# Attention stage of a hybrid encoder block: where the table sums and two of the six table evacuations of a block are made

**Profile.** The page is one execution under the profiler, slowest core; times in us unless marked ns, Lnnn a source line. Parts: engine busy times, 40 slices in busy tenths (PEclk is TensorE's granted clock), DMA queues, the critical chain, the costliest instruction groups (busy, mean ns, idle before and its releaser), DMA issues.

```text
span 1999.7 us, 30829 instructions; the slowest of 8 cores (1989.3 to 1999.7 us)
## 1 busy us (share of the span) xinstructions
PE 1824.3 (91%) x10280; PEld 918.3 (46%) x10280; DVE 927.9 (46%) x1548; ACT 681.8 (34%) x1178; POOL 379.1 (19%) x406
## 2 busy tenths in 40 slices
PE   4989777779898887999988799999999999999998
PEld 3656444435455453444434344444444444444443
DVE  4777688838787742465552123232322323232212
ACT  3644487757787751000102112121211212121111
POOL 1000333315454432242341000000000000000000
PEclk9999899989999999999999899999999999999999
DMA  8433522474453449576669921120202112020201
GB/s 199 156 121 96 116 90 101 139 171 136 134 174 115 135 125 237 169 210 212 211 162 202 163 74 53 43 85 22 96 11 87 41 43 85 27 90 11 85 1 53
DMA packets 99576, 223.77 MB, mean 112 GB/s; under 512 B 22944, under 2 KB 58272, under 8 KB 92704
## 3 DMA queue, kind: packets, MB, share of 16 engines
q1 hardware_dynamic: 66400, 169.88, 25.9%
q0 software_dynamic: 24480, 28.84, 10.2%
q10 hardware_dynamic: 8544, 23.07, 3.4%
HBM read 174.07 MB, written 76.01 MB: 125 GB/s over the span
## 4 chain that ended last, share of the span: by engine, by line
PE 75%; DVE 7%; issue 7%; DMA 5%; ACT 4%; another core or an unknown queue 1%; DVEq 0%; POOL 0%; SPq 0%; ACTq 0%; POOLq 0%
PE psum L719 15%; PE psum L705 15%; PE psum L700 15%; PE psum L575 9%; PE psum L653 5%; PE psum L639 4%; DVE arena L1115 2%; PE psum L390 2%; PE psum L625 1%; DMA arena<-w_out 1%; PE psum L362 1%; PE psum L532 1%; DMA x2s<-arena 1%; DMA arena<-w_in 1%; ACT L857 1%
## 5 line engine op out<-in xcount | busy, mean ns | idle before, releaser
L705 PE MATMUL psum<-arena 128*128 128x512 bf16 x1408 | 333.2, 380 | 3.9 <-DVE arena L1324 3.9
L700 PE MATMUL psum<-arena 128*128 128x512 bf16 x1408 | 333.7, 380 | 3.0 <-DMA arena<-w_fu 1.6
L1324 DVE TENSOR_TENSOR arena<-psum,arena 128x512 bf16<-128x512 f32 x176 | 121.5, 691 | 432.6 <-PE psum L705 416.5
L719 PE MATMUL psum<-arena 128*128 128x512 bf16 x1408 | 308.0, 381 | 12.9 <-DMA arena<-w_fd 12.9
L925 ACT ACTIVATE arena<-psum 128x512 f32<-128x512 f32 x176 | 105.0, 596 | 462.3 <-PE psum L700 455.8
L575 PE MATMUL psum<-arena 128*128 128x512 bf16 x1024 | 237.5, 385 | 21.9 <-ACT arena L857 17.7
L719 PEld LDWEIGHTS psum<-arena 128*128 128x128 bf16 x1408 | 138.1, 98 | 181.4 <-issue 16.9
L705 PEld LDWEIGHTS psum<-arena 128*128 128x128 bf16 x1408 | 137.8, 98 | 170.3 <-issue 4.6
L700 PEld LDWEIGHTS psum<-arena 128*128 128x128 bf16 x1408 | 136.8, 98 | 164.3 <-issue 6.3
L1430 POOL TENSOR_SCALAR arena<-arena 128x1 f32<-128x1 f32 x64 | 12.5, 195 | 886.1 <-ACT arena L933 554.0
L575 PEld LDWEIGHTS psum<-arena 128*128 128x128 bf16 x1024 | 99.4, 99 | 139.9 <-issue 37.4
(11 more groups left out here) (137 smaller groups left out, 2248.9 us busy)
## 6 DMA issues: line engine op xcount, KB each, us to landing
arena<-x SPq DMA_DIRECT2D x64, 512.0 KB, 4.4
arena<-x2s SPq DMA_DIRECT2D x64, 512.0 KB, 4.3
tabs<-arena SPq DMA_DIRECT2D x16, 1024.0 KB, 4.0
arena<-tabs SPq DMA_DIRECT2D x32, 512.0 KB
sgs<-arena ACTq DMA_DIRECT2D x16, 1024.0 KB, 5.5
arena<-sgs SPq DMA_DIRECT2D x16, 1024.0 KB, 10.2
x2s<-arena SPq DMA_DIRECT2D x32, 512.0 KB, 5.5
y<-arena SPq DMA_DIRECT2D x32, 512.0 KB, 2.6
```

Of the source, the lines that this page charges most:

```text
L700: ins = PE.matmul(bank(mo % 2), lhsT=wfg[mo // 4][:, k, ms], rhs=hh[:, k, :], start=k == 0, stop=k == 7)
L705: ins = PE.matmul(bank(2 + mo % 2), lhsT=wfu[mo // 4][:, k, ms], rhs=hh[:, k, :], start=k == 0, stop=k == 7)
L719: ins = PE.matmul(bank(4 + half), lhsT=aT[:, mo, sub * 128:(sub + 1) * 128], rhs=wfd[:, mo, half * 512:(half + 1) * 512], start=mo == 0, s ...
L1324: DV.tensor_tensor(out=aT[:, mo, :], in0=bank(2 + mo % 2), in1=sgf[mo % 2], op=ALU.mult).then_inc(aT_done, 1)
```

**Starting point.**

| | before |
|---|---|
| median of 3 runs | 2013.44 us (2011.28 to 2091.22) |
| profiled execution, its own time | 2000.73 us |
| its span, slowest core | 1999.7 us |
| PE busy | 1824.3 us (91%) |
| DVE busy | 927.9 us (46%) |
| ACT busy | 681.8 us (34%) |
| POOL busy | 379.1 us (19%) |
| 300 to 350 us, inside attention: PE / DVE / ACT / POOL busy | 38.45 / 41.54 / 39.93 / 18.95 us of 50 |

**Reference program.**

```python
h = rmsnorm(x); proj = h @ w_in             # q, k, v, u, g_attn, g_ssm
attn = windowed_gqa(rope(q), rope(k), v)    # band |i-j| <= 128, 8 heads, 2 kv heads
ssm = bidirectional_s5(u, ...)              # 32 groups x 16 channels, 64 complex states
merged = sigmoid(g_attn) * (attn @ w_attn_branch) + sigmoid(g_ssm) * (ssm @ w_ssm_branch)
x = x + merged @ w_out
x = x + (silu(h2 @ w_ffn_gate) * (h2 @ w_ffn_up)) @ w_ffn_down
return rmsnorm(x)

def s5_scan(...):   # one direction
    lam_bar = exp(lam * dt)
    b_bar = ((lam_bar - 1) / lam)[..., None] * (b_re + 1j * b_im)
    # h[t] = lam_bar * h[t-1] + b_bar @ u[t]; then y = Re(C h) + D u
```

**Modification.** Pool makes, behind its product, the sum of the part too; so VectorE's product is the one that is double-buffered now. The evacuations of pieces 4 and 5 of a block move from ScalarE to VectorE, behind the normalisation of step 4b+4, and the semaphore of the evacuations is split in two.

```diff
-        pa = view(R4 + 28928, [2, 16, 16], F32)
-        pb2 = [view(R4 + 30976 + i * 2048, [2, 16, 16], F32) for i in range(2)]
+        pb = view(R4 + 28928, [2, 16, 16], F32)
+        pa2 = [view(R4 + 30976 + i * 2048, [2, 16, 16], F32) for i in range(2)]
...
             def wt(b, e):
                 n = 6 * b + e
                 PE.wait_ge(tab_done, 4 * b + (2 if e < 4 else 4))
-                if n >= 2:
-                    PE.wait_ge(wev_done, n - 1)
+                if e >= 2:
+                    PE.wait_ge(wev_act, 4 * b + e - 1)
+                elif b >= 1:
+                    PE.wait_ge(wev_dve, 2 * b + e - 1)
...
# ScalarE
-                if o == 0 and b >= 1:
-                    w_evac(b - 1, 4)
-                    w_evac(b - 1, 5)
                 if o >= 2:
                     w_evac(b, 2 * o - 4)
                     w_evac(b, 2 * o - 3)
-            w_evac(15, 4)
-            w_evac(15, 5)
...
# VectorE
             def part(b, p):
                 n = 4 * b + p
-                ka, ca, _, _, dst = table_part(b, p)
-                if n >= 1:
-                    DV.wait_ge(tab_done, n)
-                tt(pa, ka, ca, ALU.mult).then_inc(pa_done, 1)
-                DV.wait_ge(pa_done, n + 1)
-                DV.wait_ge(pb_done, n + 1)
-                if b >= 2 and p == 0:
-                    DV.wait_ge(wt_done, 6 * (b - 1))
-                    DV.wait_ge(kw_done, b - 1)
-                if b >= 2 and p == 2:
+                ka, ca, _, _, _ = table_part(b, p)
+                if n >= 2:
+                    DV.wait_ge(tab_done, n - 1)
+                tt(pa2[n % 2], ka, ca, ALU.mult).then_inc(pa_done, 1)
+
+
+            def w_evac(b, e):
+                DV.wait_ge(wt_done, 6 * b + e + 1)
+                if b >= 2 and e == 4:
                     DV.wait_ge(tab_out[b % 2], 16 * (b // 2))
-                tt(dst.rearrange("p g (s h) -> p g s h", s=16), pa, pb2[n % 2], ALU.add).then_inc(tab_done, 1)
+                c0 = 1536 + (e - 4) * 256
+                DV.tensor_copy(out=stage[b % 2][:, :, c0:c0 + 256],
+                               in_=bank(6 + e % 2).rearrange("p (g c) -> p g c", g=2)).then_inc(wev_dve, 1)
...
+                if it >= 4 and it % 4 == 0:
+                    w_evac(it // 4 - 1, 4)
+                    w_evac(it // 4 - 1, 5)
                 if it + 2 < len(its):
                     part((it + 2) // 4, (it + 2) % 4)
+            w_evac(15, 4)
+            w_evac(15, 5)
...
# Pool
-                    if n >= 2:
-                        PL.wait_ge(tab_done, n - 1)
-                    PL.tensor_tensor(out=pb2[n % 2], in0=kb_, in1=cb, op=ALU.mult).then_inc(pb_done, 1)
+                    _, _, kb_, cb, dst = table_part(b, p)
+                    if n >= 1:
+                        PL.wait_ge(tab_done, n)
+                    PL.tensor_tensor(out=pb, in0=kb_, in1=cb, op=ALU.mult).then_inc(pb_done, 1)
+                    PL.wait_ge(pb_done, n + 1)
+                    PL.wait_ge(pa_done, n + 1)
+                    if b >= 2 and p == 0:
+                        PL.wait_ge(wt_done, 6 * (b - 1))
+                        PL.wait_ge(kw_done, b - 1)
+                    if b >= 2 and p == 2:
+                        PL.wait_ge(tab_out[b % 2], 16 * (b // 2))
+                    PL.tensor_tensor(out=dst.rearrange("p g (s h) -> p g s h", s=16), in0=pa2[n % 2], in1=pb, op=ALU.add).then_inc(tab_done, 1)
```

More of the change, by code:

```diff
@@ L255, in build @@
         pa_done, pb_done, tab_done = sem("pa_done"), sem("pb_done"), sem("tab_done")
-        wt_done, wev_done, kw_done, kev_done = sem("wt_done"), sem("wev_done"), sem("kw_done"), sem("kev_done")
+        wt_done, wev_act, wev_dve, kw_done, kev_done = (
+            sem("wt_done"), sem("wev_act"), sem("wev_dve"), sem("kw_done"), sem("kev_done"))
         tab_out = [sem("tab_out%d" % k) for k in range(2)]
@@ L584, in pe_scan @@
             PE.wait_ge(kev_done, 16)
-            PE.wait_ge(wev_done, 96)
+            PE.wait_ge(wev_act, 64)
+            PE.wait_ge(wev_dve, 32)
             PE.wait_ge(gz_done, 4)
@@ L807, in w_evac @@
                     A.wait_ge(tab_out[b % 2], 16 * (b // 2))
[L808 to L813, removed]
+                gi, kt = e // 2, e % 2
+                A.copy(out=stage[b % 2][:, gi, kt * 512:(kt + 1) * 512], in_=bank(6 + n % 2)).then_inc(wev_act, 1)
             A.wait_ge(QT_done, NT)
@@ L1371, in pool_program @@
                     n = 4 * b + p
-                    _, _, kb_, cb, _ = table_part(b, p)
-                    if n >= 2:
-                        PL.wait_ge(tab_done, n - 1)
-                    PL.tensor_tensor(out=pb2[n % 2], in0=kb_, in1=cb, op=ALU.mult).then_inc(pb_done, 1)
+                    _, _, kb_, cb, dst = table_part(b, p)
[10 more added lines that the diff above has]
+                    PL.tensor_tensor(out=dst.rearrange("p g (s h) -> p g s h", s=16), in0=pa2[n % 2], in1=pb, op=ALU.add).then_inc(tab_done, 1)
             PL.wait_ge(score_done, len(score_no))
@@ L1510, in store_tab @@
                 SP.wait_ge(tab_done, 4 * (b + 1))
-                SP.wait_ge(wev_done, 6 * (b + 1))
+                SP.wait_ge(wev_act, 4 * (b + 1))
+                SP.wait_ge(wev_dve, 2 * (b + 1))
                 SP.dma_start(out=tab_d[b], in_=stage[b % 2]).then_inc(tab_out[b % 2], 16)
```

**Predicted.** VectorE was taken to bound the attention stage at 11.26 us per block, with Pool the new limit near 10.4 us; 0.85 us x 16 blocks gives 14 us, so 2000 us predicted, range 1983 to 2015 us.

**After the run.** Slower: a run takes 1.4% more time than it did.

| | before | after |
|---|---|---|
| median of the runs | 2013.44 us (3 runs, before the change was timed) | 2040.56 us (4 runs) |
| ratio after / before | | 1.014, 95% interval 1.0107 to 1.0173 |
| profiled execution, its own time | 2000.73 us | 2037.67 us |
| its span, slowest core | 1999.7 us | 2036.6 us |
| core 0: first to last Pool product, start to start | 227.0 to 401.3: 174.3 us | 227.4 to 428.8: 201.4 us |

What follows compares the result with a forecast made beforehand.

Steps and rivals of the forecast that it cites:

- What bounds the stage before: Attention stage: VectorE sets the pace at 11.26 us per block of four steps, 16 blocks, about 180 us of the run.
- Pool as the new limit: Attention stage after the change: Pool, inheriting the sums, limits it near 10.4 us per block; VectorE alone would need about 9.0.
- The size of Pool's chain: Pool's product, wait, sum, wait per part: 1.06 + 1.27 us and two 0.17 us gaps, up to 2.67 us.
- The expected gain: Attention stage: 0.85 us per block x 16 = 14 us saved, little of it lost behind the stage.
- The other side: Pool and VectorE slow each other on f32 tiles: sum 1.5 us, product 1.2 us, block 12.2 us, kernel near 2028 us.

**Why the prediction was wrong.**

**What bounds the stage before.** Right. The prediction said that VectorE sets the pace, at 11.26 us per block of four parts. With the two evacuations alone moved to VectorE, and nothing else, the kernel took 1.0082 times as long (1.0061 to 1.0103). In the middle of the stage 16 of Pool's products, four blocks, took 45.0 to 45.4 us on core 0, 11.3 us per block.

**Pool as the new limit.** Right. The chain that ended last holds 9% Pool and 2% VectorE in the changed kernel; on core 0 VectorE waits 36.0 us and TensorE 53.8 us of 180 us for Pool's sums.

**The size of Pool's chain.** This is the step that failed, and it turned the sign. The prediction took a part as product 1.06 + sum 1.27 us and two gaps of 0.17 us, at most 2.67 us or 10.7 us per block, and settled near 10.4 us. Measured on core 0 (201.4 us / 63): 3.20 us per part, 12.8 us per block. That is 0.60 us per part over the 2.60 us it settled on. The term that was wrong is the product: 1.50 us on average (1.57 at the median) instead of 1.06, which is 0.44 of the 0.60. The sum was right within 0.02 us (1.29), the two gaps took 0.41 us instead of 0.34, and the last 0.07 us was the step down from 2.67. The prediction took the product's price from a kernel in which Pool always came first. There Pool started when VectorE's sum was done, and VectorE turned to attention work. About half of VectorE's products (32 of 63 on core 0) started while Pool's still ran, took 0.89 us instead of 0.69 as a rule, and left Pool's at 1.06 us. The change turns the order round: the end of Pool's sum releases Pool's next product and VectorE's next product together, VectorE starts 0.04 us earlier, and Pool's product takes 0.51 us more.

**The main cause, isolated.** With VectorE's product cut to 16 of 512 columns and everything else of the change kept, Pool's product took 1.06 us again, the stretch from Pool's first product to its last 172.5 us instead of 201.4 us, and the kernel 0.9964 times the kernel before (0.9933 to 0.9994), instead of 1.014 times. So VectorE's product, running against Pool's, is worth 28.9 us of the stage (29.3 us measured to the start of the gates), more than the loss of 22.2 us there. The surcharge goes where that product goes: with it moved beside Pool's sum, the product fell to 1.06 us, the sum rose from 1.26 to 1.68 us, and the kernel stayed 1.0126 times as long as before. The evacuations did not cause the loss: with them back on ScalarE and the sums on Pool, the ratio was 1.0163 (1.0136 to 1.0189).

**Which operations collide.** VectorE's work on PSUM did not lengthen Pool's operations in this case. In the changed kernel (core 0) Pool's sum ran beside VectorE's normalisation and evacuations and took its usual 1.26 us, and Pool's next product started with more than half a microsecond of the evacuations left and took its usual 1.06 us:

```profile
306.21 1.26 POOL L1384 TENSOR_TENSOR arena<-arena 128x512 bf16<-128x512 f32 x1 [0.33 <-PE psum L472]
306.55 0.42 DVE L1110 TENSOR_TENSOR arena<-psum,arena 128x256 bf16<-128x256 f32 x1 [0.17 <-DVE arena L1120]
306.89 1.28 DVE L1140 CAST arena<-psum 128x512 bf16<-128x512 f32 x2
307.61 1.06 POOL L1376 TENSOR_TENSOR arena<-arena 128x512 f32<-128x512 f32 x1
```

The Trainium skill, page "SBUF — State Buffer", section "Who interferes with whom", states that a VectorE instruction with two SBUF inputs contends with a GpSimd instruction that reads SBUF, and that one with at most one SBUF input, outside the 2-port modes, doesn't. This case agrees with both halves: the product from two SBUF inputs stretched Pool's product from 1.06 to 1.57 us, while the normalisation, from PSUM and one SBUF input, and the evacuations, from PSUM, left Pool's sum at 1.26 us and its product at 1.06 us.

**The expected gain, even without the collision.** The forecast of 14 us was too high. With VectorE's product cut to 16 columns, which takes the collision off Pool, the gates started 7.1 us earlier than before, counted from Pool's first product, and the timed runs gained 7 us too. Four blocks took 43.5 to 43.8 us beside 45.0 to 45.4 us before: 10.9 us per block, where the forecast had 10.4. Pool's chain of two dependent operations is nearly as long as the VectorE work that it replaced. Taking 10.4 us, between the case where the sum is as cheap as the product (9.8 us) and 10.7 us, had no row behind it: the one price at hand for the sum, 1.27 us, gives 10.7. The gaps of 0.17 us came from VectorE; Pool's two gaps took 0.41 us together, in this kernel too.

**The other side.** The prediction named it: Pool and VectorE slow each other, a block takes 12.2 us, the kernel ends near 2028 us. The direction came true, at 12.8 us per block and 2040.56 us, but not in that form. The prediction let both operations become slower, the sum to 1.5 us and the product to 1.2 us; measured, the product took 1.50 us and the sum 1.29 us, because only the operation that starts second is held up, and in 54 of 64 steps that was Pool's product. A row that pointed to it was at hand: VectorE's product averaged 778 ns in the kernel before and its other SBUF operation of that size 692 ns. That was the same collision, with VectorE as the one held up.

**What to carry to other kernels.**

Before work moves from VectorE to GpSimd, list VectorE's operations with two SBUF inputs that will then run beside it, and price each GpSimd operation as if such an operation stood in front of it whenever one semaphore releases both engines. Take a duration only from a place where the neighbour did the same as it will do after the change. And a chain of dependent operations on one slow engine (product, wait, sum, wait) is to be added up in full, for it can become as long as the work it relieves. Which of the two engines is held up is settled by the order of their starts, here by 0.04 us. Letting Pool's product start first in every step would, by the durations measured here, put the delay on VectorE, which had 36 us of waiting ahead of its products; that was not tried.

**What the runs showed of the hardware.**

- The stretch can be worked out from start times. The second operation is lengthened by what is left of the first when it starts, less about 0.14 us. Pool's product started with 0.65 us of VectorE's left (304.27 + 0.69 - 304.31) and took 0.51 us more; Pool's sum, with VectorE's product moved beside it, took 0.46 us more with 0.59 us left and 0.34 us more with 0.46 us left; VectorE's product with 0.59 us of Pool's left (307.61 + 1.06 - 308.08) took 0.44 us more than 0.69. It holds far beyond these four. In the changed kernel, in the one with VectorE's product moved beside Pool's sum and in the one with only the sums on Pool, on all 8 cores, about 490 of Pool's operations per kernel started inside a VectorE product; each was lengthened by the time left less 0.12 to 0.16 us. The one exception is a near tie in the changed kernel, on cores 0 to 3 (starts 0.01 to 0.02 us apart), where Pool's record starts first and Pool was lengthened all the same. This looks as if one stood still while the other finishes, save for the first 0.14 us or so; what happens inside that time no run shows. The Trainium skill, "SBUF — State Buffer", section "SBUF: two separate sides", calls the port pair that VectorE and GpSimd share an exclusive lock held for the whole instruction, the later one being fully blocked. By that rule the first of these would be 0.65 us longer; the trace agrees but for the 0.14 us.
- A short operation is held up as long as a full one: VectorE's operation of 16 columns took 0.18 us ahead of Pool's, and 1.06 us when it started with 1.03 us of Pool's left.
- TensorE's granted clock in this stage was lower in the slower kernels. Two windows each of core 0, after, before, with VectorE's product cut to 16 columns, and with only the two evacuations moved (us of the window; busy us and instructions of PE, PEld, DVE, ACT and POOL; mean granted clock, DMA share, GB/s):

```profile
250.00:300.00 50.00, 36.12 (x378) 21.04 (x377) 33.21 (x92) 32.51 (x63) 43.71 (x33) 0.93 0.25 88
300.00:350.00 50.00, 35.60 (x390) 21.20 (x388) 32.38 (x89) 32.34 (x63) 43.56 (x32) 0.93 0.26 88
```

```profile
250.00:300.00 50.00, 35.94 (x422) 22.09 (x427) 41.40 (x111) 40.33 (x81) 18.41 (x19) 1.00 0.27 92
300.00:350.00 50.00, 36.59 (x431) 22.62 (x435) 41.81 (x112) 39.96 (x80) 18.66 (x18) 1.00 0.30 107
```

```profile
250.00:300.00 50.00, 38.22 (x446) 22.61 (x444) 32.43 (x105) 38.01 (x74) 42.89 (x37) 1.00 0.29 97
300.00:350.00 50.00, 38.05 (x446) 23.17 (x447) 31.50 (x105) 38.64 (x75) 42.52 (x38) 1.00 0.30 102
```

```profile
250.00:300.00 50.00, 37.52 (x394) 22.25 (x393) 42.27 (x110) 33.16 (x64) 16.91 (x16) 0.92 0.26 88
300.00:350.00 50.00, 39.19 (x413) 23.66 (x412) 42.26 (x112) 34.72 (x67) 17.30 (x17) 0.91 0.26 89
```

On core 0 the clock stayed at full speed (2.4 GHz) in these windows before the change and with the short product, at 11.3 and 10.9 us per block. After the change, at 12.8 us per block, its mean was 0.93 (0.97 from 350 to 400 us), so part of the time was spent at the lower level of 1.2 GHz. There TensorE stood still for up to 2.4 us at a time ahead of a matmul, waiting for Pool's sum. It was lower too, 0.91 to 0.92, with the evacuations alone moved and Pool mostly idle, so it doesn't take Pool as the limit. Whether the lower clock cost anything beyond the waits was not tried; in the changed kernel the parts add up to the stage's length without it (1.50 + 1.29 us and 0.41 us of gaps are 3.20 us).
